# Attention values with a zero block, new step lists, and an earlier split of one gate tile, in a two-layer streaming encoder

**Profiler page.** One profiled execution on the slowest core, in us unless ns is written; L12 is line 12 of the kernel. 1 busy time (PEld: TensorE's weight loads), 2 busy tenths in 40 slices (PEclk: granted clock), 3 DMA queues, 4 the chain that ended last, 5 costly groups with the idle time before them and its releaser, 6 DMA issues.

```text
span 547.5 us, 10991 instructions; the slowest of 8 cores (540.1 to 547.5 us)
## 1 busy us (share of the span) xinstructions
PE 530.8 (97%) x4414; PEld 509.2 (93%) x4414; DVE 406.8 (74%) x751; ACT 320.6 (59%) x564; POOL 46.4 (8%) x79
## 2 busy tenths in 40 slices
PE   8999999899999999999999999997999999999997
PEld 7978877798999999999999999986989999999997
DVE  3778787668667776777556547988977999998773
ACT  6755455665544444445444456886458787777540
POOL 1125345002000000000001110000010000000000
PEclk9989999998889999999999999989999999999999
DMA  8876543225876666656666576500667888777860
GB/s 228 299 231 194 156 148 111 71 69 168 247 220 179 183 195 189 193 174 183 186 190 187 178 249 221 152 1 1 187 221 221 267 293 274 250 255 247 264 210 18
DMA packets 29890, 102.75 MB, mean 188 GB/s; under 512 B 3440, under 2 KB 5488, under 8 KB 29696
## 3 DMA queue, kind: packets, MB, share of 16 engines
q1 hardware_dynamic: 28512, 98.77, 58.1%
q10 hardware_dynamic: 1328, 3.29, 2.0%
HBM read 100.81 MB, written 1.46 MB: 187 GB/s over the span
## 4 chain that ended last, share of the span: by engine, by line
PE 90%; DVE 5%; ACT 2%; DMA 1%; issue 1%; SPq 0%; DVEq 0%; ACTq 0%
PE ps L335 80%; PE ps L489 5%; DMA x<-x_d 1%; DVE wlo L915 1%; PE ps L477 1%; DVE sco L1175 1%; PE ps L425 1%; PE ps L563 1%; DVE ptl L1190 1%; DVE xs L946 1%; PE ps L609 0%; PE ps L589 0%; PE ps L429 0%; ACT pth L874 0%; DVE sco L1185 0%
## 5 line engine op out<-in xcount | busy, mean ns | idle before, releaser
L915 DVE TENSOR_TENSOR wlo<-raw,whi 128x1024 fp32r<-128x1024 f32 x176 | 215.6, 1230 | 75.8 <-ACT whi L674 75.3
L335 PE MATMUL ps<-xhl,whi 128*128 128x256 f32 (+3 forms) x1440 | 252.4, 308 | 2.7 <-DVE wlo L915 1.3
L674 ACT ACTIVATE whi<-raw 128x1024 fp32r<-128x1024 f32 x176 | 184.9, 1054 | 109.3 <-PE ps L335 105.5
L335 PEld LDWEIGHTS ps<-xhl,whi 128*128 128x128 f32 x1440 | 211.1, 192 | 7.5 <-issue 3.6
L335 PE MATMUL ps<-xhl,wlo 128*128 128x160 f32 (+3 forms) x928 | 173.5, 266 | 0.0
L335 PEld LDWEIGHTS ps<-xhl,wlo 128*128 128x128 f32 x928 | 147.7, 192 | 0.0
L335 PE MATMUL ps<-hid,whi 128*128 128x256 f32 (+1 forms) x528 | 108.1, 303 | 0.0
L335 PE MATMUL ps<-hid,wlo 128*128 128x256 f32 (+1 forms) x352 | 91.7, 260 | 0.0
L335 PEld LDWEIGHTS ps<-hid,whi 128*128 128x128 f32 x528 | 87.1, 189 | 0.0
L335 PEld LDWEIGHTS ps<-hid,wlo 128*128 128x128 f32 x352 | 66.8, 190 | 0.0
L489 PE MATMUL ps<-xs,dw 128*32 128x256 f32 (+1 forms) x512 | 30.1, 388 | 1.1 <-DVE xs L946 1.1
(11 more groups left out here) (164 smaller groups left out, 518.8 us busy)
## 6 DMA issues: line engine op xcount, KB each, us to landing
raw<-w_d SPq DMA_DIRECT2D x176, 512.0 KB, 4.5
dw<-dw_d SPq DMA_DIRECT2D x8, 512.0 KB, 5.5
bias<-bias_d ACTq DMA_DIRECT2D x1, 2048.0 KB, 10.4
x<-x_d SPq DMA_DIRECT2D x4, 286.0 KB, 7.1
y_d<-x SPq DMA_DIRECT2D x8, 80.0 KB, 3.6
sbias<-sbias_d ACTq DMA_DIRECT2D x1, 320.0 KB, 7.2
conv_d<-st SPq DMA_DIRECT2D x1, 240.0 KB, 2.6
small<-small_d SPq DMA_DIRECT2D x1, 209.0 KB, 9.1
```

Of the source, the lines that this page charges most:

```text
L335: return nc.tensor.matmul(o, w[:, wc], src, start=start, stop=stop)
L674: nc.scalar.activation(whi[wslot(n)][:], raw[n % RAW][:], ACT.Copy).then_inc(w_hi, 1)
L915: nc.vector.tensor_tensor(wlo[wslot(n)][:], raw[n % RAW][:], f(whi[wslot(n)][:]), ALU.subtract).then_inc(w_lo, 1)
```

**Old kernel.**

- median of 3 runs: 546.26 us (545.66 to 547.03)
- the profiled execution: 549.33 us; span of its slowest core 547.5 us, the other cores 540.1 to 545.2
- TensorE busy: 530.8 us, 97%
- VectorE busy: 406.8 us, 74%
- ScalarE busy: 320.6 us, 59%
- GpSimd busy: 46.4 us, 8%
- chain that ended last: TensorE 90%, VectorE 5%, ScalarE 2%, DMA 1%

**Computes.**

```python
def qkv_proj(h, w_qkv, qn_g, kn_g):
    u = h @ w_qkv
    q, k, v = jnp.split(u, [N_HEADS * HEAD_DIM, (N_HEADS + N_KV) * HEAD_DIM], axis=-1)
    q = rms_norm(q.reshape(B, T, N_HEADS, HEAD_DIM), qn_g)   # 16 heads of 64
    k = rms_norm(k.reshape(B, T, N_KV, HEAD_DIM), kn_g)      # 4 heads of 64
...
def sink_attention(q, k, v, dist, valid, sinks):
    s = jnp.einsum('bnqkgd,bnskd->bkgnqs', q, k).astype(jnp.float32) * SCALE
    s = s - alibi_slopes()[:, :, None, None, None] * dist
    s = jnp.where(valid, s, NEG)
    m = jnp.maximum(jnp.max(s, axis=-1, keepdims=True), sk)
    p = jnp.exp(s - m)
    denom = jnp.sum(p, axis=-1, keepdims=True) + jnp.exp(sk - m)
    p = (p / denom).astype(v.dtype)
    return jnp.einsum('bkgnqs,bnskd->bnqkgd', p, v)
...
xp = xp + mixer(rms_norm(xp, g_mix[i]))
xp = xp + swiglu_ffn(rms_norm(xp, g_ffn[i]), w_gate[i], w_up[i], w_down[i])
```

**Modification.** Five things.

- The value tiles `vh`, `vl` get three blocks of 64 columns per head pair: values of head 0, zeros, values of head 1. The product of head 0 takes blocks 0 and 1 as its stationary operand, that of head 1 blocks 1 and 2, and all twelve matmuls of a unit sum into one region: rows 0 to 63 hold head 0, rows 64 to 127 head 1. ScalarE's copy and VectorE's subtraction then take all 128 rows at once. POOL writes the zeros at the start, in two memsets, and the values step waits for them.
- The score matmuls alternate between the two row halves, product by product.
- The three step lists are new; the spins are 4, 5 and 3 instead of 4, 7 and 5.
- In the output projection the split of the third gate tile (G1) moves: on ScalarE ahead of the sixth row of x, on VectorE behind the seventh sum. For the last norm POOL makes three sums instead of two, so TensorE takes no pair of squares itself.
- `qtmp` and `tq` now lie in the room of `sq`, which makes space for the larger value tiles.

```diff
-POOL_SUMS = (1, 3, 3, 2)
+POOL_SUMS = (1, 3, 3, 3)
...
+PRODUCTS = ((0, 0), (0, 1), (1, 0))
+SIZE = {2: P, 3: TS}
...
 PE_STEPS = steps((
-    "k0 k1 h0 v0 h1 v1 q0 q1 h2 vt0 q2 h3 q3 vt1 h4 q4 S0 h5 h6 q5 q6 S1 h7 T0 h8 q7 S2 S3 h9 T1 V0 "
-    "w4 S4 T2 w7 S5 V1 T3 V2 T4 V3 T5 V4 V5 w5"))
+    "k0 k1 h0 v0 h1 v1 q0 q1 h2 q2 h3 vt0 q3 h4 q4 h5 S0 h6 q5 S1 q6 h7 T0 S2 q7 vt1 h8 S3 T1 h9 V0 w4 T2 "
+    "V1 S4 T3 S5 V2 w5 T4 V3 T5 V4 V5 w3"))
 ACT_STEPS = steps((
-    "k0 W0 h0 W1 k1 r0 W2 h1 W3 W4 r1 q0 h2 q1 vt0 r2 W5 h3 q2 W6 vt1 r3 h4 r4 q3 q4 h5 h6 r5 E0 q5 "
-    "r6 W7 q6 W8 h7 T0 r7 h8 E1 r8 q7 E2 h9 W9 r9 T1 V0 E3 T2 E4 T3 E5 V1 V2 T4 W10 V3 T5 W11 V4 V5"))
+    "W0 k0 k1 W1 h0 r0 W2 h1 r1 W3 W4 q0 W5 q1 h2 W6 r2 q2 h3 vt0 h4 q3 r3 r4 h5 q4 h6 r5 W7 E0 q5 r6 E1 "
+    "h7 T0 r7 q6 vt1 h8 E2 r8 q7 T1 h9 E3 r9 T2 W8 V0 W9 T3 E4 V1 E5 W10 V2 T4 V3 T5 V4 V5 W11"))
 DVE_STEPS = steps((
-    "k0 k1 W0 h0 W1 v0 W2 h1 r0 v1 q0 W3 r1 q1 h2 W4 r2 q2 vt0 W5 h3 q3 r3 vt1 h4 q4 r4 S0 h5 W6 r5 "
-    "q5 h6 q6 N0 S1 h7 r6 t0 r7 h8 S2 q7 N1 r8 N2 h9 S3 r9 t1 o0 S4 N3 t2 N4 S5 t3 N5 o1 o2 t4 o3 t5 "
-    "W7 o4 o5 W8 W9 W10 W11"))
+    "k0 k1 h0 W0 W1 r0 v0 h1 W2 r1 v1 W3 q0 W4 q1 W5 h2 q2 W6 r2 h3 q3 vt0 h4 r3 q4 r4 h5 S0 r5 h6 q5 S1 "
+    "N0 q6 r6 N1 h7 S2 r7 t0 q7 h8 vt1 S3 t1 N2 h9 r8 N3 r9 t2 S4 t3 S5 N4 W7 o0 N5 t4 o1 W8 t5 o2 o3 o4 "
+    "o5 W9 W10 W11"))
...
-                    for s in range(2):
-                        r = slice(HD * s, HD * (s + 1))
-                        for e in range(2):
-                            o = ps[:, 4 + s, 256 * e:256 * (e + 1)].rearrange("p (z n) -> p z n", z=2)
...
+                    for e in range(2):
+                        for a, b in PRODUCTS:
+                            for s in range(2):
+                                r = slice(HD * s, HD * (s + 1))
+                                o = ps[:, 4 + s, 256 * e:256 * (e + 1)].rearrange("p (z n) -> p z n", z=2)
...
+                pe.wait_ge(consts, 10)
+                if kind == "own":
+                    o = ps[:, b, 0:256].rearrange("p (e n) -> p e n", e=2)
...
+                    for i, (r, z, part) in enumerate(parts):
+                        V = [v[0:r, z, gp, s:s + 2, :].rearrange("p a b -> p (a b)") for v in (vh, vl)]
+                        ph, pl = part(pth[u % 2], s, z), part(ptl[u % 2], s, z)
+                        nc.tensor.matmul(o, V[0], ph, start=(s + i == 0), stop=False)
+                        nc.tensor.matmul(o, V[1], ph, start=False, stop=False)
+                        ins = nc.tensor.matmul(o, V[0], pl, start=False, stop=(s + i == 2))
...
+                    src, dst = heads_out(i, key)
+                    nc.scalar.activation(oh[dst], src, ACT.Copy).then_inc(o_hi, 1)
             for d in range(KD):
-                if d < KD - 3:
+                if d < KD - 2:
                     hi(N_AT["wo", d] + AHEAD)
                 freed(act, ("wo", d))
...
-            for d in range(KD - 3, KD):
-                hi(N_AT["wo", d] + AHEAD)
-                if d == KD - 2:
-                    factors(3)
+            hi(N_AT["wo", KD - 2] + AHEAD)
+            factors(3)
+            hi(N_AT["wo", KD - 1] + AHEAD)
...
+                    src, dst = heads_out(i, key)
+                    nc.vector.tensor_tensor(ol[dst], src, f(oh[dst]), ALU.subtract).then_inc(free(key), 1)
             for d in range(KD):
                 add_own(("wo", d), d, x_part)
                 if d:
                     x_low(3, d - 1)
                 if d < KD - 3:
                     low(N_AT["wo", d] + AHEAD)
+                elif d == KD - 2:
+                    low(N_AT["wo", d - 1] + AHEAD)
             x_low(3, KD - 1)
-            for d in range(KD - 3, KD):
+            for d in range(KD - 2, KD):
                 low(N_AT["wo", d] + AHEAD)
...
+            pool.wait_ge(consts, 8)
+            nc.gpsimd.memset(f(vh[:, :, :, 1, :]), 0.0).then_inc(consts, 1)
+            nc.gpsimd.memset(f(vl[:, :, :, 1, :]), 0.0).then_inc(consts, 1)
```

More of the change, by code:

```diff
@@ L209, in build @@
         sb("s_room", [P, 2 * NE + NE + 4 * NT + 2 * QUADS * NX])
+        with ExitStack() as c:
+            qtmp = sb("qtmp", [P, 2, NQ], F32, c)
+            tq = [sb(f"tq{i}", [P, NK], F32, c) for i in range(2)]
         sq = sb("sq", [P, 4, 2, NK])
@@ L228, in build @@
         qraw = [sb(f"qraw{i}", [P, NQ]) for i in range(3)]
-        qtmp = sb("qtmp", [P, 2, NQ])
-        tq = [sb(f"tq{i}", [P, NK]) for i in range(2)]
         kh = sb("kh", [P, 2, 2 * SEG], F32R)
@@ L532, in scores @@
                     pe.wait_ge(qk_lo, 2 * j + 4)
-                    for s in range(2):
-                        r = slice(HD * s, HD * (s + 1))
-                        for e in range(2):
-                            o = ps[:, 4 + s, 256 * e:256 * (e + 1)].rearrange("p (z n) -> p z n", z=2)
[L537 to L541, removed]
+                    for e in range(2):
[3 more added lines that the diff above has]
+                                o = ps[:, 4 + s, 256 * e:256 * (e + 1)].rearrange("p (z n) -> p z n", z=2)
+                                K = (kh, kl)[b][r, j // 2, :].rearrange("p (z n) -> p z n", z=2)[:, :, 0:P]
+                                ins = nc.tensor.matmul(o, (qh, ql)[a][r, 2 * j + e, :], K, start=(a + b == 0), stop=(a == 1))
                 else:
@@ L544, in scores @@
                     pe.wait_ge(cache_lo, 2)
[L545 to L550, removed]
+                    for a, b in PRODUCTS:
+                        for s in range(2):
+                            r = slice(HD * s, HD * (s + 1))
+                            ins = nc.tensor.matmul(ps[:, 4 + s, 0:WIN + TS], (qsh, qsl)[a][r, j, :], (skh, skl)[b][r, j, :],
+                                                   start=(a + b == 0), stop=(a == 1))
                 ins.then_inc(s_full, 1)
@@ L577, in values @@
                 b = take(("pv", u))
-                for s in range(2):
[L579 to L591, removed]
+                pe.wait_ge(consts, 10)
+                if kind == "own":
+                    o = ps[:, b, 0:256].rearrange("p (e n) -> p e n", e=2)
+                    gp, parts = j // 2, [(P, z, lambda p, s, z: p[:, s, :, z, :]) for z in range(2)]
+                else:
+                    o = ps[:, b, 0:P]
+                    gp, parts = j, [(r, 2 + z, lambda p, s, z: p[0:SIZE[z], s, 0, z - 2, :]) for z, r in ((0, P), (1, TS))]
+                for s in range(2):
+                    for i, (r, z, part) in enumerate(parts):
[4 more added lines that the diff above has]
+                        ins = nc.tensor.matmul(o, V[0], pl, start=False, stop=(s + i == 2))
                 ins.then_inc(t_full, 1)
@@ L882, in _ @@
                     full(act, key)
-                    for s in range(2):
-                        r = slice(HD * s, HD * (s + 1))
-                        if kind == "own":
-                            src = ps[r, bank(key), 256 * s:256 * (s + 1)].rearrange("p (e n) -> p e n", e=2)
-                            ins = nc.scalar.activation(oh[r, 2 * j:2 * j + 2, TS:], src, ACT.Copy)
-                        else:
-                            src = ps[r, bank(key), P * s:P * (s + 1)].rearrange("p (e n) -> p e n", e=4)
-                            ins = nc.scalar.activation(oh[r, 4 * j:4 * j + 4, 0:TS], src, ACT.Copy)
-                    ins.then_inc(o_hi, 1)
+                    src, dst = heads_out(i, key)
+                    nc.scalar.activation(oh[dst], src, ACT.Copy).then_inc(o_hi, 1)
             for d in range(KD):
-                if d < KD - 3:
+                if d < KD - 2:
                     hi(N_AT["wo", d] + AHEAD)
@@ L1199, in _ @@
                     dve.wait_ge(o_hi, i + 1)
-                    for s in range(2):
-                        r = slice(HD * s, HD * (s + 1))
-                        m, z = (2, (r, slice(2 * j, 2 * j + 2), slice(TS, NQ))) if kind == "own" else (
-                            4, (r, slice(4 * j, 4 * j + 4), slice(0, TS)))
-                        w0 = (256 if kind == "own" else P) * s
-                        src = ps[r, bank(key), w0:w0 + (256 if kind == "own" else P)].rearrange("p (e n) -> p e n", e=m)
-                        ins = nc.vector.tensor_tensor(ol[z], src, f(oh[z]), ALU.subtract)
-                    ins.then_inc(free(key), 1)
+                    src, dst = heads_out(i, key)
+                    nc.vector.tensor_tensor(ol[dst], src, f(oh[dst]), ALU.subtract).then_inc(free(key), 1)
             for d in range(KD):
```

28 lines of the change are left out of this document (17 added, 11 removed).

**Predicted.** It took TensorE as busy 97% but stopped by VectorE, whose queue paces the new order; 5.2 us from attention plus 1.85 from the gate tile, 7.05, takes the median 546.26 to 539.2 us, range 537.6 to 542.3.

**After the run.** The kernel now needs 1.4% less time.

| | before | after |
|---|---|---|
| median | 545.66 us (544.45 to 547.03, 5 runs) | 538.75 us (536.68 to 539.90, 5 runs) |
| ratio | | 0.9862, 95% interval 0.9839 to 0.9886 |
| profiled execution, its span | 549.33 us, 547.5 | 538.75 us, 536.9 |

The ratio makes the gain 1.4%, about 7.5 us of 546; the two medians differ by 6.9. Executions in which one die ran at a clearly lower clock are left out of every ratio here.

The account below looks back on a forecast made before the run.

Parts of the forecast that it names:

- q4 to the projection: Attention stage: q4 to r9 19.8 us, on to t5 12.15, tail 3.05; the output projection starts 5.5 us earlier.
- The walk: Hand pass over the three engine lists, each step at the latest of its engine and its semaphores, priced from old rows.
- VectorE being the pace: Attention stage: VectorE has work almost without a break, so its queue sets the pace.
- S0 and S3 give nothing: Alternating scores save 0.35 us per own unit on TensorE, but at these two units nothing on the path.
- close call: At S1 and S3, VectorE was to arrive within 0.2 us of scores written and unit 1 turned.
- the row's estimate: Own scores on TensorE: old trace shows nine start places for twelve matmuls; alternating makes six, so 1.25 becomes 0.9 us.
- The path gains only the tail's 0.55: Zero block: room on VectorE ahead of t5 is filled by W7 and W8; only full-height tail copies save 0.55 us.
- 0.3 for a fall: Attention stage: allowance for a clock fall outside the walk, 0.3 us, leaving 5.2 of the 5.5.
- Rival 1: Attention stage: TensorE falls to the low clock and T0, q7, T4, V5 come late; 1.5 to 3 us, about 541.5; chance 0.20.
- Fewer spins: nothing: Four fewer spins, some 0.2 us each, gain nothing; if they held the clock up, the price is the fall.
- The gate tile: Fused start: TensorE's stop for the third gate tile goes, 1.3 us, and a square pair, 0.54; together 1.85.
- rival 3: Alternating halves don't overlap: 540.7, chance 0.07; or the gate tile's stop moves to row 7 or the mean: 540.2, chance 0.04.

**Why the prediction was right, and where it was not.**

The time, 539.2, lies 0.45 us from the median measured, and the ratio it implies, 0.987, inside the interval.

- **q4 to the projection.** VectorE's list, priced step by step, gave 35.0 us for three parts that measured 35.33 together. The walk's near misses were there too: VectorE idles 0.42 us at S4 (0.2 forecast) and 0.59 for ScalarE, at t3 and t4 (0.5 forecast, at t3 and N4). In all it idles about 1.5 us up to t5 where the walk had 0.7, and the steps themselves take about 0.5 less than priced; that these nearly cancel is luck.
- **"VectorE being the pace" failed as the only limit.** Adding to VectorE cost its full price, but relieving it of 1.25 us gave nothing: up to h8 the path through T0, q7 and vt1 is as long as its queue, and the rest went to slower N steps.
- **"S0 and S3 give nothing" failed for S3.** The order of the scores is worth 1.0: about 0.3 each for S1, S3 and S4, and 0.09 for S0. A later S3 is a later T1 on TensorE, for which VectorE then waits; the walk had called that place a close call, within 0.2 us, and still put S3 at nothing. A unit measured 0.98, not 0.9. The Trainium skill, TensorEngine Tiling (Array Packing), section Overview, names up to 2x for such a small dimension. The trace has 1.25 to 0.98, as half of the overlap was there before; the row's estimate was nearer, if too high by 0.08.
- **"The path gains only the tail's 0.55" of the zero block was mis-sized.** It is 1.75 under the new lists. The two o steps that remain ahead of t5 take 0.88 each without it and 0.33 with it, from start to start, which is 1.1 on VectorE, and the tail gives 0.6 (0.55 forecast). I had set the 1.1 against the W steps moved there and called it room. The total did not suffer, as the walk had priced the new o steps at 0.4.
- **The clock was taken with the wrong sign.** I held back 0.3 for a fall, as in before. There a fall is on every core of the profiled execution; in the change half of the cores have none, and those gain 6.0 against the usual 41.2, while a core with a fall gains 4.6, below the 5.2 of the forecast. (The forecast counted from core 3, whose stage of 40.40 is 0.8 shorter than the usual; against that a core without a fall gains just 5.2.) The two lie around the forecast, and the slowest core is of either kind (by its mean clock, with a fall in three of the five executions), so in this part it is luck that the sum fits. Rival 1 named the place (T4 late by a fall) and nearly the price (1.5), but the stage had a fall before as well, so it is a gain not made and not a loss against before.
- **"Fewer spins: nothing" was not tested by itself.** With six spins more, or with none, the ratio's interval overlaps that of the change; but none at all gives a fall on every core, so the spins do hold the clock up, which the prediction had only as an if.
- **The gate tile.** 1.3 + 0.54 forecast; the stop is gone from TensorE's waits, the start is 1.5 shorter, and the squares are worth 0.53 alone. POOL's third sum takes 0.88, not the 1.2 allowed; it ends at 391.38 and TensorE's first matmul on it starts at 392.32, so the cover is 0.9 (0.8 forecast). Under the old lists that cover is not there, and the stop moves to the mean on half of the cores, as the second part of rival 3 had it. The sum on GpSimd's timeline of core 5, and its use on TensorE's:

```profile
390.50 0.88 POOL L1248 TENSOR_TENSOR ssum<-ssum,sq 128x320 f32<-128x320 f32 x1 [2.93 <-ACT sq L901]
...
392.32 0.74 PE L435 MATMUL ps<-ssum,ones_d 128*128 128x160 f32 x4
```

**What to carry to other kernels.**

Walk the new order engine by engine with the durations of the old trace, and give the sum from it, not from "what each edit saves": here the same two edits are worth 1.0 us under one order and 2.75 under another. When an engine's queue is full, test it from both sides, since adding work to it proves only that it is a limit, and taking work away shows the next. An edit that removes one stop can bring out another close behind it, so test it under the order in which it will run. Compare stages per core, split by granted clock, before a difference in time is put down to an edit.

**What the runs showed of the hardware.**

- The granted clock can fall at the start of a dense stretch of matmuls that follows a thin one, and cost 2.8 us there (24.6 against 21.8 with the lists alone), as much as a good order had gained. Idle matmuls in the thin stretch lower the number of falls (21 of 40 cores without one, against none of 32; six more did not lower it further, 10 of 24) and, once a fall has come, are themselves slow and on the path (2.14 us in place of 1.37).
- Equal waits do not give equal clocks: cores 5 and 6 of the change both stopped 0.78 us at the same step, and one fell. In the run with two value regions seven cores waited 0.7 us at the output projection, and three of them ran slow there. With the lists alone cores 1 and 5 had that wait too, behind stretches with TensorE busy 72% and 71%, and only core 1 fell. What decides stays open.
- GpSimd's small subtractions (0.25 to 0.31 and 0.46 to 0.51 us) beside VectorE's scaling made that 0.21 to 0.28 us longer. Beside VectorE's subtraction with an operand in PSUM (t0, 1.22 us in both kernels) they cost nothing.
